# The up products of the last feed-forward part, ordered by weight half instead of by chunk

### What is the reference?

```python
D_MODEL, SEQ, D_FF_2 = 2048, 256, 4 * 2048

def second_block(x, mem, ...):
    ...
    x = x + cross_attention(...)
    hm = rms_norm_2(x, g_mlp[i])                       # (1, 256, 2048)
    x = x + jnp.square(jax.nn.relu(hm @ w_up[i])) @ w_down[i]   # w_up (2048, 8192), w_down (8192, 2048)
    return x
```

### What was edited?

For each piece in `features`, all sixteen products with high weights are issued first, then all sixteen with low weights. Before, the two alternated chunk by chunk. The products, their operands, their sizes, the bank, the wait and the signal are the same; the first product still opens the bank and the last low product still closes it.

```diff
                 pe.wait_ge(w_ready, p + 1)
                 for c in range(KC):
-                    hi, lo = w_hi[:, s, c * P:(c + 1) * P], w_lo[:, s, c * P:(c + 1) * P]
-                    mm(ps[:, bank, :], hi, pairs[:, c], start=c == 0, stop=False)
-                    last = mm(ps[:, bank, T:2 * T], lo, pairs[:, c, 0], start=False, stop=c == KC - 1)
+                    mm(ps[:, bank, :], w_hi[:, s, c * P:(c + 1) * P], pairs[:, c], start=c == 0, stop=False)
+                for c in range(KC):
+                    last = mm(ps[:, bank, T:2 * T], w_lo[:, s, c * P:(c + 1) * P], pairs[:, c, 0],
+                              start=False, stop=c == KC - 1)
                 last.then_inc(acc_done, 1)
```

### Where does the old version spend its time?

How to read it: one execution, slowest core, us unless ns; L and a number is a source line. 1 busy time by engine, 2 the same in 40 slices (tenths; PEclk the granted TensorE clock), 3 DMA queues, 4 the chain that set the end, 5 groups by cost and what they waited for, 6 DMA issues and landing times.

```text
span 3293.6 us, 41280 instructions
## 1 busy us (share of the span) xinstructions
PE 3276.2 (99%) x16658; PEld 2777.1 (84%) x16658; DVE 2216.6 (67%) x1898; ACT 1524.3 (46%) x1520; POOL 188.3 (6%) x272
## 2 busy tenths in 40 slices
PE   8999999999999999999999999999999999999999
PEld 7888888888888888888888888999889888888887
DVE  6565777777776565776777676577776656665565
ACT  6644444443445654444444445347554533333333
POOL 0101000000000000000000000000030000000000
PEclk9999999999999999999999999999999999999999
DMA  7456777777755446867777754433354455555554
GB/s 284 153 179 227 267 261 251 249 251 260 254 197 196 171 167 210 277 243 266 252 255 244 266 201 162 154 141 144 139 204 147 174 192 188 187 187 191 190 191 166
DMA packets 106523, 686.29 MB, mean 208 GB/s; under 512 B 14064, under 2 KB 16144, under 8 KB 29616
## 3 DMA queue, kind: packets, MB, share of 16 engines
q1 hardware_dynamic: 84128, 591.43, 49.7%
q0 software_dynamic: 22288, 93.31, 9.2%
HBM read 640.81 MB, written 2.10 MB: 195 GB/s over the span
## 4 chain that ended last, share of the span: by engine, by line
PE 98%; DVE 1%; DMA 1%; ACT 0%; issue 0%; DVEq 0%; POOL 0%
PE ps L539 24%; PE ps L540 24%; PE ps L541 24%; PE ps L521 7%; PE ps L498 3%; PE ps L522 3%; PE ps L499 3%; PE ps L500 3%; PE ps L561 1%; DVE w_lo L1784 1%; PE ps L644 0%; PE ps L633 0%; PE ps L689 0%; DMA gain_rows_sb<-in_gain_rows 0%; PE ps L603 0%; PE ps L910 0%
## 5 line engine op out<-in xcount | busy, mean ns | idle before, releaser
L1199 ACT ACTIVATE w_hi<-w_raw 128x2048 fp32r<-128x2048 f32 x558 | 1067.3, 1915 | 1194.3 <-DMA w_raw<-in_weights 1194.3
L1784 DVE TENSOR_TENSOR w_lo<-w_raw,w_hi 128x2048 fp32r<-128x2048 f32 x558 | 1277.3, 2296 | 486.6 <-ACT w_hi L1199 484.0
L539 PE MATMUL ps<-w_hi,actsb 128*128 128x512 f32 x1440 | 562.5, 391 | 0.0
L541 PE MATMUL ps<-w_lo,actsb 128*128 128x512 f32 x1440 | 560.5, 389 | 0.0
L540 PE MATMUL ps<-w_hi,actsb 128*128 128x512 f32 x1440 | 560.4, 389 | 0.0
L539 PE MATMUL ps<-w_hi,h_hi 128*128 128x512 f32 x1216 | 473.8, 390 | 0.0
L540 PE MATMUL ps<-w_hi,h_lo 128*128 128x512 f32 x1216 | 473.3, 389 | 0.0
L541 PE MATMUL ps<-w_lo,h_hi 128*128 128x512 f32 x1216 | 473.2, 389 | 0.0
L521 PE MATMUL ps<-actsb,w_hi 128*128 128x512 f32 x960 | 339.8, 399 | 0.0
L541 PEld LDWEIGHTS ps<-w_lo,actsb 128*128 128x128 f32 x1440 | 270.4, 188 | 56.0
L540 PEld LDWEIGHTS ps<-w_hi,actsb 128*128 128x128 f32 x1440 | 270.5, 188 | 55.2
(11 more groups left out here) (388 smaller groups left out, 3969.8 us busy)
## 6 DMA issues: line engine op xcount, KB each, us to landing
w_raw<-in_weights SPq DMA_DIRECT2D x558, 1024.0 KB, 4.8
gate_rows<-in_conv_rows POOLq DMA_DIRECT2D x20, 1024.0 KB, 5.0
up_rows<-in_conv_rows POOLq DMA_DIRECT2D x20, 1024.0 KB, 8.8
gate_prev<-gate_tokens POOLq DMA_DIRECT2D x20, 508.0 KB, 5.6
gate_next<-gate_tokens POOLq DMA_DIRECT2D x20, 508.0 KB, 6.8
up_prev<-up_tokens POOLq DMA_DIRECT2D x20, 508.0 KB, 5.7
up_next<-up_tokens POOLq DMA_DIRECT2D x20, 508.0 KB, 6.9
w_raw<-in_weights SPq DMA_DIRECT2D x4, 512.0 KB, 8.2
```

Source lines behind the costliest of these rows:

```text
L539: mm(o, a_hi, hi, start=first and c == 0, stop=False)
L541: end = mm(o, a_hi, lo, start=False, stop=last and c == 3)
L1199: A(w_hi[:, s], w_raw[:, s], ACT.Identity).then_inc(hi_done, 1)
L1784: tt(w_lo[:, s], w_raw[:, s], hi_of(w_hi[:, s]), ALU.subtract).then_inc(w_ready, 1)
```

### How long did it take before?

| what | value |
|---|---|
| time, median of 3 runs (lowest, highest) | 3293.95 us (3293.8, 3294.86) |
| the profiled execution's own time | 3295.38 us |
| its span in the profile | 3293.6 us |
| TensorE busy | 3276.2 us, 99% |
| VectorE busy | 2216.6 us, 67% |
| ScalarE busy | 1524.3 us, 46% |
| chain that ended last, by engine | PE 98%, DVE 1%, DMA 1% |
| mean granted clock of TensorE | 0.999 of full speed |

### What happened to the run time?

Run time stayed within half a per cent, down by 0.17%.

| | before | after |
|---|---|---|
| median of 20 runs (lowest, highest) | 3294.65 us (3291.62, 3295.73) | 3288.91 us (3284.83, 3291.01) |
| ratio, 95% interval | 1 | 0.9983 (0.9977 to 0.9989) |
| span of the profiled execution | 3293.6 us | 3287.0 us |
| mean granted clock of TensorE | 0.999 | 0.999 |

The kernel is 0.17% faster. Two lines of the profile after answer to the earlier trace rows: the critical chain from 2900 to 3000 us, and the page's group of the high up products, now line 520 (output <- inputs, count, then busy us and mean ns of one, then idle us before them).

A forecast was written before the change was run, and what follows sets the result against it. The prediction took TensorE alone to bound the kernel where the change acts. Sixty up pieces saving 0.097 us each give 5.8 us, so 3293.95 - 5.8 = 3288.1 us, with a range of 3286.6 to 3292.5 us.

The forecast's parts named there:

- That TensorE alone sets the time of this stage: Last feed-forward part: TensorE's products form the critical chain, 45% in up pieces, so any gain per product reaches the end.
- That the cost lies in unequal sizes of neighbours, and can be read as the difference between the pair and the two unmixed streams: Up pieces: an alternating pair takes 0.353 us, unmixed streams together 0.3467 us; changes of size cost about 0.0065 us a pair.
- That sixteen low products in a row hold 0.120 us: Low runs of up pieces: 256-column products keep the 0.120 us of an unmixed stream with weight loads at the same spacing.
- the prediction's strongest way to the other side: Low runs slower by say 0.02 us a product, 19 us less the gain, about 3307 us; slower by over 0.2%: chance 0.08.
- That each change of size costs the same, so that 2 of 32 changes keep 2/32 of the cost: Each up piece keeps 2 of 32 changes of size, so it saves 16 x 0.0065 x 30/32 = 0.097 us.
- The forecast gain: Over the 60 up pieces, 0.097 us saved in each, 5.8 us in all, 0.18% faster.
- The forecast time of 3288.1 us: Whole kernel: 3293.95 us before less 5.8 us, with nothing added for waits and signals; within 0.2%: chance 0.76.

### Why was the prediction right, and which of its steps missed?

The change acts in the 60 up pieces. Each holds sixteen high products (high half of the weights, 512 columns) and sixteen low ones (low half, 256 columns); four up pieces follow one another, and then four down pieces, whose products all have 512 columns. The main cause of the measured outcome is that TensorE no longer alternates 512-column with 256-column products. Each of the 960 pairs takes 0.3476 us in place of 0.3532 us, start to start, which is 5.38 us over the 60 pieces; the whole kernel went from 3294.65 to 3288.91 us (ratio 0.9983, interval 0.9977 to 0.9989).

**That TensorE alone sets the time of this stage: right.** The critical chain from 2900 to 3000 us consists of its products before and after, and the time that the pieces lost appears in full at the end: the down products between the up pieces take 305.84 us before and 305.82 us after, and the stretch behind the last up piece takes 43.32 us in both traces.

**That the cost lies in unequal sizes of neighbours, and can be read as the difference between the pair and the two unmixed streams: right.** The pair of before takes 0.3532 us, unmixed products of 512 and 256 columns take 0.2267 and 0.1200 us, so the alternation costs 0.0065 us a pair. Four kernels that keep the alternation show that nothing else that was tried in it costs:

- With low products of 512 columns, alternating, a product takes 0.2267 us, as in an unmixed stream. Turns of high and low weights, and activations read twice in a row, are free at equal sizes.
- With the high products cut into two of 256 columns, so that all have one size, a product takes 0.120 us, although the half of the bank that is written keeps changing.
- With the low products added into the other half of the bank a piece takes 5.651 us, unchanged.
- With low products of 384 columns, alternating, a pair costs 0.0066 us over the unmixed streams, as much as with 256. So the cost needs unequal sizes, and not a low product as short as 256 columns.

**That sixteen low products in a row hold 0.120 us: right.** They take 1.91 us. That they could run slower, all adding into one half of a bank or with only 256 columns to hide a weight load behind, was the prediction's strongest way to the other side, and it did not come. The stretch from which the rate was read has one load in three that brings the weights of the load before it once more; in the low runs every load brings new ones, and the rate is the same.

**That each change of size costs the same, so that 2 of 32 changes keep 2/32 of the cost: wrong.** This step missed, and its effect on the sum is small. It left 0.0065 us of the cost in a piece; measured are 5.562 - 5.547 = 0.015 us (5.547 us is sixteen times 0.3467 us, a piece without any cost), which is 0.5 us more over the 60 pieces. The starts after the change, as medians over pieces with the same place in their block, in ns to the next start, show how the cost is spread:

```
high products 1 to 16, first piece of a block, after 512-column products:
227 227 227 227 227 227 227 227 227 227 227 227 227 227 227 227
high products 1 to 16, second piece, after 256-column products:
233 236 228 233 231 227 227 227 227 227 227 227 227 227 227 227
low products 1 to 16, all pieces:
113 119 120 120 120 120 120 120 120 120 120 120 120 120 120 120
```

Going from 512 to 256 columns costs nothing here; the first two low products even come 8 ns sooner. Going back to 512 columns costs about 27 ns, spread over the five products that follow. In the alternation the high products take 236.5 ns on average, 9.8 more than in an unmixed stream, and the low ones 116.7 ns, 3.3 less, so a pair pays 6.5 ns for its two changes. That the next low product comes before the 27 ns are spent would explain why it pays so little; no run isolates this. With the high and low products in turns of four, a quarter of the changes leaves 0.061 of 0.104 us, 58% and not 25%, and each four high products after low ones take 0.93 us in place of 0.91 us. So the price of a change is not fixed, and it depends on how many products of one size stand on either side.

The forecast gain was 5.8 us and the pieces gave 5.38 us. That the two medians differ by 5.74 us, closer to the forecast, is luck: the other 0.36 us does not lie in the pieces. The forecast time of 3288.1 us lies 0.8 us under the measured median, and 0.7 us of that comes from its start, 3293.95 us from three runs, where twenty runs of the same kernel gave 3294.65 us.

Why a pair of unequal sizes takes longer inside TensorE stays open. In the up pieces nearly every weight load starts 1 to 6 ns after the start of the product ahead of it, in alternation and in runs alike, and in all kernels every product keeps its own load. The loads are shown 0.19 us long. A product shorter than that is not enough for the cost, since 256-column products in a row keep 0.120 us. But in every mix that cost something the wide product took longer (0.2267 us) and the narrow one less (0.1733 or 0.1200 us) than a load; whether two unequal sizes on the same side of 0.19 us cost as well, no run shows.

### What carries over to other kernels?

Where TensorE is busy without a gap, read the distance from start to start of its products, unmixed and mixed, from stages that the trace already has; the difference, times the count, is the most that regrouping by size can bring. Here that is 960 x 0.0065 us = 6.2 us, of which 5.4 us came. Group long: turns of four gave 2.6 us, less than half of what turns of sixteen gave, since each return from narrow to wide slows several of the products that follow. A size that is kept equal by moving more columns loses: with 512 columns on both sides the kernel took 3389.9 us in place of 3293.18 us.

### What did the runs show of the hardware that was not expected?

- In unmixed streams of these products, each with its own load of 128x128 weights and at a granted clock of 1.00 in these stretches (2.4 GHz), the distance from start to start is 226.7 ns for 512 columns, 173.3 ns for 384 and 120.0 ns for 256: 13.3 ns above the number of columns over 2.4 GHz at all three sizes. The Trainium skill, in TensorE: Matmul & The Clock Gate, section Back-to-back issue gap, gives N/2.4 + 2.5 ns for a warm, isolated product, 215.8 ns for 512 columns and 109.2 ns for 256. These streams, which are not isolated products, run 10.8 ns above it at both sizes, and for them the measured distances decide.
- Products of 512 columns are slowed in the wake of 256-column ones, up to five places on, by 27 ns in all, and just as much at the start of a down piece, which follows a low product in both kernels (the first ten down products take 2.293 us before and 2.294 us after, where ten unmixed ones would take 2.267 us). With a low run of 384 columns both directions cost: the low run takes 2.80 us in place of 2.773 us, and the high run behind it 3.67 us in place of 3.63 us.
- The durations shown for products say little of this. High products are shown with a mean of 399 ns before and 390 ns after, at distances of 236 and 228 ns. The Trainium skill, in Perfetto Trace Analysis, section Tensor Engine Instruction (MATMUL, LD_WEIGHTS), says that the profiler estimates the end of a product and does not observe it. That the records here overlap by 0.16 us and more fits with this but does not show it. Starts are what to measure by.
